# A hybrid attention and expert-retrieval trunk: expert routing of the first step in two parts, a third resident weight block, and a gather ring of 11 rows

### Which function is being tuned?

```python
q = (xt @ w_query).reshape(t, 8, 256)
s1 = einsum('thd,kd->thk', q[..., :128], keys1)      # 128 keys each
s2 = einsum('thd,kd->thk', q[..., 128:], keys2)
top1, idx1 = top_k(s1, 16)
top2, idx2 = top_k(s2, 16)
cand = (top1[..., :, None] + top2[..., None, :])     # 256 per head
best, pos = top_k(cand, 16)
expert_id = ...                                      # idx1 * 128 + idx2, picked by pos
a = gelu(einsum('cd,chkd->chk', x, u[expert_id])) * softmax(best)
y = einsum('chk,chkd->cd', a, v[expert_id])          # 128 rows of u and 128 of v per token
```

### What was edited?

Block 4 (the stick-breaking queries' weights) becomes a third resident block; in step 0 six blocks instead of eight go through the gather ring, which shrinks from 13 rows to 11. Runs of `spread` cover 4 groups instead of 8. In step 0 the first four of the first eight key scores (two heads) are made as soon as two query blocks are there; VectorE routes these two heads completely and signals `s_quarter`, on which the first 32 gathers depend, then routes the other two heads. The dots of step 0 are placed from `g0e` of step 0 to `kvup` of step 1 (before: `g1b` to `head3`), and a new place `turn0` in front of attention takes the turn to `v`.

```diff
--- before.py
+++ after.py
@@ -61,8 +61,8 @@
 NB = len(BLOCKS)
 WSLOTS = 2
 BLOCK_FILLS = ["fq", "fk", "fv", "cc", "sq", "sk", "sv", "wo0", "wo1", "wo2"] + [f"wq{i}" for i in range(6)]
-RES_BLOCKS = [11, 14]
-RING_BLOCKS = [[2, 3, 4, 5], [8, 9, 10, 12]]
+RES_BLOCKS = [4, 11, 14]
+RING_BLOCKS = [[2, 3, 5], [8, 9, 10]]
 RING_HOME = {i: (use, k) for use, row in enumerate(RING_BLOCKS) for k, i in enumerate(row)}
 STREAM = [(n, i) for n in range(DEPTH * TILES) for i in range(NB)
           if i not in RES_BLOCKS and (n or i not in RING_HOME)]
@@ -79,12 +79,12 @@
     return n % TILES + 1
 
 
-R = 13
+R = 11
 G = 4
 GROUPS = PICKS // G
 HALF = PICKS // 2
 QUAD = P // G
-RUN = 8
+RUN = 4
 RUNS = QUAD // RUN
 SPREAD = QUAD - 1 + RUN * QUAD
 
@@ -92,14 +92,15 @@
 HEAD_POINTS = [1, 3, 5, 7, 9, 10, 11, 12, 13, 14, 15]
 
 
-PLACE_NAMES = (["cc", "sq", "sk", "sv", "cum", "kvup"] + ["head1", "head3", "turn"] + [f"head{i}" for i in HEAD_POINTS[2:]]
+PLACE_NAMES = (["cc", "sq", "sk", "sv", "cum", "kvup", "turn0"] + ["head1", "head3", "turn"] + [f"head{i}" for i in HEAD_POINTS[2:]]
                + ["y", "z", "wo0", "wo1", "wo", "ffn"]
                + ["g0" + x for x in "abcdef"] + ["g1" + x for x in "abcd"] + ["last"])
 PLACES = [(n, x) for n in range(STEPS) for x in PLACE_NAMES]
 
 
-PHASES = {m: ((m + 1, "cc") if m else (0, "g1b"), (m + 1, "head3"), (m + 1, "turn"), (m + 1, "turn"), (m + 1, "last"))
-          for m in range(STEPS - 1)}
+PHASES = {m: ((m + 1, "cc"), (m + 1, "head3"), (m + 1, "turn"), (m + 1, "turn"), (m + 1, "last"))
+          for m in range(1, STEPS - 1)}
+PHASES[0] = ((0, "g0e"), (1, "kvup"), (1, "turn0"), (1, "turn0"), (1, "last"))
 TAIL = [m for m in range(STEPS) if m not in PHASES]
 U_AT, V_AT = {p: [] for p in PLACES}, {p: [] for p in PLACES}
 TURN_AT, ADD_AT, SPREAD_AT = {}, {}, {p: [] for p in PLACES}
@@ -203,6 +204,7 @@
         out.append((n, "ncT", "v"))
         out.append((n, "cqT", "v"))
         out += [(n, x, "a") for x in ("qTm", "kTm")]
+        at("turn0")
         for i in range(HEADS):
             out.append((n, f"p{i}", "a"))
             if i == 3:
@@ -373,6 +375,9 @@
         s_best = sem("s_best")
         s_bexp = sem("s_bexp")
         s_ids = sem("s_ids")
+        s_quarter = sem("s_quarter")
+        s_keysq = sem("s_keysq")
+        s_qfull = sem("s_qfull")
         s_gain = sem("s_gain")
         s_row = [sem(f"s_row{i}") for i in range(R)]
         s_dot = sem("s_dot")
@@ -499,7 +504,11 @@
 
             def rows_of_u(m, i):
 
-                if i % (GROUPS // 2) == 0:
+                if m == 0 and i == 0:
+                    pool.wait_ge(s_quarter, 1)
+                elif m == 0 and i == GROUPS // 4:
+                    pool.wait_ge(s_ids, ROUTE_NO[0, 0])
+                elif i % (GROUPS // 2) == 0:
                     pool.wait_ge(s_ids, ROUTE_NO[m, i // (GROUPS // 2)])
                 if m == 0 and i == 0:
                     pool.wait_ge(pa_full, PA.full(0, BLOCK_FILLS[RING_BLOCKS[-1][-1]]))
@@ -627,6 +636,7 @@
                 pe.wait_ge(s_knope, n + 1)
                 transposes(n, "kTm", [k_rows[:, i, :] for i in range(MH)], rows=MD).then_inc(pb_full, 1)
                 rows(n, "kvup")
+                rows(n, "turn0")
                 pe.wait_ge(pb_free["v"], PB.done(n, "ncT"))
                 pe.wait_ge(pa_free["a"], PA.done(n, "kvup"))
                 pe.wait_ge(pb_free["a"], PB.done(n, "kTm"))
@@ -707,10 +717,20 @@
                 rows(n, "ffn")
                 pe.wait_ge(pb_free["a"], PB.done(n, "gT1"))
 
+                def first_scores():
+                    pe.wait_ge(pa_free["a"], PA.done(n, "wq1"))
+                    fill(n, PY, "py", py_free, "ks0")
+                    for k in range(4):
+                        mm = nc.tensor.matmul(yp[:, k * NK:(k + 1) * NK], qT_peer[:, k, :],
+                                              keys_sb[:, k % 2, :],
+                                              start=True, stop=True)
+                    mm.then_inc(s_qfull, 1)
+
                 def key_scores(g):
                     pe.wait_ge(pa_free["a"], PA.done(n, f"wq{3 * g + 2}"))
-                    fill(n, PY, "py", py_free, f"ks{g}")
-                    for k in range(8):
+                    if n or g:
+                        fill(n, PY, "py", py_free, f"ks{g}")
+                    for k in range(0 if n or g else 4, 8):
                         mm = nc.tensor.matmul(yp[:, k * NK:(k + 1) * NK], qT_peer[:, k, :],
                                               keys_sb[:, k % 2, :],
                                               start=True, stop=True)
@@ -720,6 +740,8 @@
                 rows(n, "g0a")
                 cols_T(n, 11, "wq1")
                 rows(n, "g0b")
+                if n == 0:
+                    first_scores()
                 cols_T(n, 12, "wq2")
                 key_scores(0)
                 cols_T(n, 13, "wq3")
@@ -878,6 +900,7 @@
                                pb[0:MD, PB.slot(n, "kTm"), :].rearrange("p (a n) -> p a n", n=P)
                                ).then_inc(pb_free["a"], 1)
                 places(n, "kvup")
+                places(n, "turn0")
 
             def first(n, i):
 
@@ -952,11 +975,15 @@
                     nc.scalar.copy(qT_peer[:, 3 * (i % 3):3 * (i % 3) + w // P, :].rearrange("p a n -> p (a n)"),
                                    pa[:, PA.slot(n, f"wq{i}"), 0:w]).then_inc(pa_free["a"], 1)
 
+                def first_scores():
+                    act.wait_ge(s_qfull, 1)
+                    nc.scalar.copy(key_s[:, 0:4, :].rearrange("p a n -> p (a n)"), yp[:, 0:512]).then_inc(s_keysq, 1)
+
                 def key_scores(g):
                     act.wait_ge(py_full, PY_FULL[n, f"ks{g}"])
 
                     act.wait_ge(s_keysfree, ROUTE_NO[n, g] - 1)
-                    for j in range(2):
+                    for j in range(0 if n or g else 1, 2):
                         link(nc.scalar.copy(key_s[:, 4 * j:4 * j + 4, :].rearrange("p a n -> p (a n)"),
                                             yp[:, j * 512:j * 512 + 512]))
                     act.sem_inc(s_keys, 1)
@@ -1254,45 +1284,64 @@
                             ins = nc.vector.match_replace(out=s, in_to_replace=v[:, a:b], in_values=s, imm_value=GONE)
                         link(ins)
 
-            def routing(n, g):
-                layer = n // TILES
-                rows(n, f"g{g}a")
-                if g == 0:
-                    rows(n, "g0b")
-                dve.wait_ge(s_keys, ROUTE_NO[n, g])
-                best16([key_s[:, k, :] for k in range(8)], [top[:, k, :] for k in range(8)],
-                       [top_i[:, k, :] for k in range(8)])
-                dve.sem_inc(s_keysfree, 1)
-                link(nc.vector.tensor_copy(top_f[:], top_i[:]))
-                rows(n, "g0c" if g == 0 else "g1b")
+            def top_keys(a, b):
+
+                best16([key_s[:, k, :] for k in range(a, b)], [top[:, k, :] for k in range(a, b)],
+                       [top_i[:, k, :] for k in range(a, b)])
+
+            def top_pairs(g, a, b):
+
                 pair = top[:].rearrange("p (h k) n -> p h k n", k=2)
-                for j in range(4):
+                for j in range(a, b):
                     ins = nc.vector.tensor_tensor(cand[:, j, :].rearrange("p (a b) -> p a b", b=TOPK),
                                                   bc(pair[:, j, 0, :], 2, TOPK), bc(pair[:, j, 1, :], 1, TOPK), ALU.add)
                 link(ins)
                 bs = best[:, 4 * g:4 * g + 4, :]
-                best16([cand[:, j, :] for j in range(4)], [bs[:, j, :] for j in range(4)],
-                       [pos[:, j, :] for j in range(4)])
-                flat = pos[:].rearrange("p a n -> p (a n)")
-                nc.vector.tensor_scalar(pos_h[:, 0, :], flat, 4, None, ALU.logical_shift_right)
-                link(nc.vector.tensor_scalar(pos_h[:, 1, :], flat, TOPK - 1, None, ALU.bitwise_and))
-                link(nc.vector.tensor_copy(pos_f, pos_h))
-                rows(n, "g0d" if g == 0 else "g1c")
-
+                best16([cand[:, j, :] for j in range(a, b)], [bs[:, j, :] for j in range(a, b)],
+                       [pos[:, j, :] for j in range(a, b)])
+                flat = pos[:].rearrange("p a n -> p (a n)")[:, a * TOPK:b * TOPK]
+                nc.vector.tensor_scalar(pos_h[:, 0, a * TOPK:b * TOPK], flat, 4, None, ALU.logical_shift_right)
+                link(nc.vector.tensor_scalar(pos_h[:, 1, a * TOPK:b * TOPK], flat, TOPK - 1, None, ALU.bitwise_and))
+                link(nc.vector.tensor_copy(pos_f[:, :, a * TOPK:b * TOPK], pos_h[:, :, a * TOPK:b * TOPK]))
+
+            def pick_ids(n, g, a, b, done):
+                layer = n // TILES
+                at, to = a * TOPK, b * TOPK
                 for k in range(2):
-                    hot = cand[:].rearrange("p a n -> p (a n)").rearrange("p (m i) -> p m i", i=TOPK)
```

(36 more changed lines are left out.)

### What does the profiler show before the change?

One profiled execution on the slowest core, in us unless ns is written; L12 is line 12 of the kernel. 1 busy time (PEld: TensorE's weight loads), 2 busy tenths in 40 slices (PEclk: granted clock), 3 DMA queues, 4 the chain that ended last, 5 costly groups with the idle time before them and its releaser, 6 DMA issues.

```text
span 3201.4 us, 30467 instructions
## 1 busy us (share of the span) xinstructions
PE 1776.7 (55%) x10528; PEld 1030.3 (32%) x10528; DVE 2007.1 (63%) x4869; ACT 346.4 (11%) x883; POOL 1950.8 (61%) x2064
## 2 busy tenths in 40 slices
PE   8734488425883378721786227842578337850055
PEld 6623236302452135411253113631236213420011
DVE  1398725885278952889237982488627795199800
ACT  2200110002100031000200012100210003100000
POOL 1046664666656765567655667566665676667775
PEclk8766589757997589955798658976689657975576
DMA  8189999999999999999999999999999999999998
GB/s 333 35 320 400 409 411 405 413 410 409 410 401 412 409 396 413 410 411 410 401 414 407 411 409 406 400 413 411 406 407 410 412 409 384 411 366 410 410 410 342
DMA packets 315479, 1253.83 MB, mean 392 GB/s; under 512 B 35520, under 2 KB 36544, under 8 KB 300480
## 3 DMA queue, kind: packets, MB, share of 16 engines
q0 software_dynamic: 294912, 1073.87, 84.6%
q1 hardware_dynamic: 20416, 178.02, 13.5%
HBM read 1249.66 MB, written 2.10 MB: 391 GB/s over the span
## 4 chain that ended last, share of the span: by engine, by line
DMA 35%; DVE 23%; PE 20%; POOL 15%; issue 6%; ACT 1%; POOLq 0%; SPq 0%; DVEq 0%; ACTq 0%
DMA ring<-in_v_dram,ids_T 18%; DMA ring<-in_u_dram,ids 16%; DVE ring L1337 15%; POOL ring L521 11%; PE acc L762 7%; PE pa L563 6%; POOL ring L509 4%; PE pa L574 3%; PE pb L543 1%; DVE top_i L1250 1%; DVE scr L1254 1%; DVE pos L1250 1%; DVE scr L1287 1%; PE yp L666 1%; DVE best L1247 1%
## 5 line engine op out<-in xcount | busy, mean ns | idle before, releaser
L509 POOL DMA_INDIRECT ring<-in_u_dram,ids x1024 | 965.4, 943 | 631.6 <-DVE dots L1337 218.9
L521 POOL DMA_INDIRECT ring<-in_v_dram,ids_T x1024 | 974.0, 951 | 598.6 <-PE acc L762 318.7
L1337 DVE CUSTOM_DVE_ANT_0 ring<-ring,acc 128x1024 f32<-128x1024 f32 x1024 | 1207.0, 1217 | 72.6 <-DMA ring<-in_u_dram,ids 52.3
L762 PE MATMUL acc<-ring,spread 128*32 128x512 f32 x4096 | 610.5, 723 | 316.0 <-DMA ring<-in_v_dram,ids_T 315.8
L563 PE MATMUL pa<-hT,w_ring 128*128 128x128 f32 x2640 | 332.3, 289 | 21.7 <-DVE scr L1094 14.7
L762 PEld LDWEIGHTS acc<-ring,spread 128*32 128x32 f32 x4096 | 133.1, 121 | 649.0 <-issue 643.1
L563 PEld LDWEIGHTS pa<-hT,w_ring 128*128 128x128 f32 x2640 | 323.1, 204 | 52.6 <-issue 43.2
L574 PE MATMUL pa<-w_ring,hT 128*128 128x384 f32 (+1 forms) x704 | 231.8, 483 | 10.0 <-DMA w_ring<-in_w_blocks_dram 9.3
L543 PE MATMUL pb<-consts,scr 128*128 128x128 f32 (+1 forms) x600 | 129.4, 346 | 190.6 <-DVEq L1143 125.5
L641 PE MATMUL pa<-kT_fox,qT 64*128 64x128 f32 (+3 forms) x96 | 68.5, 815 | 289.7 <-DVE nmax L1159 282.8
L1247 DVE MAX8 top<-scr 128x8 f32<-128x128 f32 x256 | 52.6, 278 | 255.1 <-ACTq L962 254.5
(11 more groups left out here) (148 smaller groups left out, 1715.2 us busy)
## 6 DMA issues: line engine op xcount, KB each, us to landing
w_ring<-in_w_blocks_dram SPq DMA_DIRECT2D x82, 1536.0 KB, 9.3
w_ring<-in_w_blocks_dram SPq DMA_DIRECT2D x22, 1024.0 KB, 8.1
ring<-in_u_dram,ids POOLq DMA_INDIRECT x1024, 13.7
ring<-in_v_dram,ids_T POOLq DMA_INDIRECT x1024, 9.7
ring<-in_w_blocks_dram SPq DMA_DIRECT2D x6, 1536.0 KB, 17.7
w_res<-in_w_blocks_dram SPq DMA_DIRECT2D x4, 1536.0 KB, 14.0
x_all<-in_x_dram SPq DMA_DIRECT2D x4, 512.0 KB, 18.3
ring<-in_w_blocks_dram SPq DMA_DIRECT2D x2, 1024.0 KB, 13.3
```

The lines of the kernel that those rows point to most:

```text
L509: pool.indirect_dma_start(out=ring[:, slot_of(k), :], out_offset=None, in_=u_d, in_offset=bass.IndirectOffsetOnAxis(ap=ids[:, i * G + j:i ...
L521: pool.indirect_dma_start(out=ring[:, slot_of(k), :], out_offset=None, in_=v_d, in_offset=bass.IndirectOffsetOnAxis(ap=ids_T[:, i * G + j: ...
L762: mm = nc.tensor.matmul(acc[j * QUAD:(j + 1) * QUAD, c * 512:c * 512 + 512], spread[:, q % 2, j, first:first + QUAD], ring[:, slot_of(v_no ...
L1337: nc.vector.tensor_tensor_reduce(row, row, acc[:], 1.0, 0.0, ALU.mult, ALU.add, dots[:, i * G + j:i * G + j + 1]).then_inc(s_dot, 1)
```

### What were the times without the change?

| | before |
|---|---|
| time, median of 3 (range) | 3203.83 us (3203.66 to 3205.5) |
| span of the profiled execution | 3201.4 us |
| TensorE busy | 1776.7 us (55%) |
| VectorE busy | 2007.1 us (63%) |
| GpSimd busy | 1950.8 us (61%) |
| moved by DMA | 1253.83 MB |
| gathers of `u`, 1024, GpSimd busy | 965.4 us, 943 ns each |
| gathers of `v`, 1024, GpSimd busy | 974.0 us, 951 ns each |
| dots, 1024, VectorE busy | 1207.0 us, 1217 ns each |

### Faster or slower?

Change in run time: +1.7%.

The changed kernel takes 3258.16 us (median of 4, 3253.58 to 3262.88) against 3204.66 us for the kernel before, run beside it: ratio 1.0166, interval 1.0154 to 1.0179. It is 53.5 us slower. The profiled executions took 3252.3 and 3201.4 us.

The account below looks back on a forecast made before the run. The DMA engines were taken to set the pace from about 177 us on. From 3204 us, 23 for fewer bytes and 13 for earlier gathers came off and 8 for the smaller ring went on: 3176 us, range 3162 to 3194.

Parts of the forecast that it names:

- What bounds the kernel: From about 177 us to the end the 16 DMA engines set the pace; before that they idle.
- The bytes: Block 4 resident, loaded twice instead of eight times: 9.4 MB less in steps 1, 2, 3, 5, 6, 7; 23 us gained.
- The ring: Gathers of V: 11 rows leave 7 behind TensorE's four-row release instead of 9; 2.6 us less bridged, 8 us over seven steps.
- weights would fill the gaps: In TensorE's pauses, weights fill some of the gaps, so the smaller ring was counted at 8 us over seven steps.
- counter case: Seven V phases, about 24 pauses each, a quarter idling DMA 2.6 us more: 44 us, about 3212 us; slower: 0.06.
- The head start: Step 0: first gather near 156 instead of 175.42; 11 rows, 14 us brought forward, counted as 13 with VectorE nearly full.
- Runs of 4 groups in `spread`: Spread runs of 4 still leave four groups, about 20 us, to make the next one; nothing charged.

### Why was the prediction wrong?

The forecast was 3176 us (3162 to 3194), faster with a chance of 0.87, built as 3204 less 23 less 13 plus 8. The kernel took 3258.2 us against 3204.7 us. The main cause of the measured slowdown is the gather ring: **with the ring cut from 13 to 11 rows in the kernel before, and only the order of step 0's weight blocks fitted to it, the kernel took 3261.8 us against 3204.5 us, 57 us more.** The parts are +57.3 (ring of 11), -2.1 (`spread` in runs of 4, within noise), -20.7 (third resident block, from two kernels that differ by it and by the length of the runs) and +15.9 us (routing of step 0 in two parts, its dots with the rows of `u` placed earlier, and a new place of the turn to `v`, from which on the sums of `v` are placed). Their sum is +50.4 us; the whole change measured +53.5 us, so little is left for an interplay of the parts.

- **What bounds the kernel** was right: from the first gather to the end the DMA engines set the time, at 404 to 414 GB/s when fed. Whatever leaves them idle is lost for good.
- **The bytes** were right: the third resident block was taken for 23 us (9.4 MB at 410 GB/s) and is worth about 21 us, to within a few us. The bytes fell from 1253.83 to 1244.39 MB.
- **The ring** was the term that failed. The mechanism was named correctly: two rows fewer shorten by 2.6 us the pause of TensorE that the ring bridges, and a gather of `v` does land 7.1 us after its issue instead of 9.7. But the ring was charged at 8 us, three such losses in the whole run, and costs 57. The step that failed is that weights would fill the gaps. They do not: of 138 single microseconds in the `v` phases that moved less than 80% of 411 GB/s (61 before), 107 had no transfer of weights starting in them. Time less bytes at 411 GB/s, weights included, grows in the `v` phases from 38 to 82 us, as much as 17 losses of 2.6 us, and it grows in the `u` phases too, from 12 to 26 us, which the sum had left out altogether. The cost is also far from proportional. With 12 rows the kernel took 3215.2 us, 10.7 us more, and the next row cost 46.6 us. The forecast's own counter case (2.6 us lost in a quarter of 168 pauses) named the right danger and gave a slower kernel a chance of only 0.06, but its sum is wrong: a quarter of 168 is 42, and 42 times 2.6 us is 109 us and not 44, which would have made the kernel take 3277 us and not 3212. That the 44 us lie next to the 43 us that the `v` phases did lose is luck. There are fewer pauses than it assumed, 119 in the eight `v` phases before, some 15 in each and not 24.
- **The head start** was the second term that failed. It was counted as 13 us gained. The first gather did go out 20 us earlier (155.1 against 175.4 us), but the `u` phase of step 0 is limited by VectorE, which has to route six of the eight heads and take 128 dots in it. The dots placed earlier (early dots) pushed back the numbers of the other four heads from 237 to 270 us, and the DMA engines fell to 239 GB/s from 240 to 280 us (387 before) while VectorE was busy 39.2 of 40 us. The first gather of `v` went out at 363.6 us, and at 363.7 us before. The forecast had read "38.56 of 40 us" for VectorE and drew only 1 us from it.
- **The new place of the turn to `v`** was not in the sum at all, and it costs 16 us. It puts the first heads of step 1's attention into the stretch in which TensorE must also release rows. With the ring, blocks and runs of before and only the new routing, early dots and new turn, the kernel took 3220.4 us; with the turn, the sums and the end of the dots put back behind head 3, and the early start of the dots kept, it took 3204.1 us. The `v` phase of step 0 went from 217.5 us at 374 GB/s to 198.3 us at 410 GB/s. The lower clock of TensorE may have a part in it that was not separated: from 390 to 400 us it was granted 0.50 with the early turn, and 1.00 with the turn put back.
- **Runs of 4 groups in `spread`** were rightly charged nothing: 3202.3 us by themselves, against 3204.5 us.

The Trainium skill, on its page "Perfetto Trace Analysis", section "Optimization Strategy", reads repeated gaps on the engine that should be saturated as a possible lack of SBUF for the next tile, the buffer count among the causes. This case's traces agree. The DMA engines are that engine, and their rate in the `v` phase of step 1 falls from 406 to 402 to 392 GB/s as the ring goes from 13 to 12 to 11 rows. The same page of the Trainium skill, in "Summary: the profiler window per engine type", says that for a DMA issued by GpSimd the profiled interval is the making of descriptors and hides the movement of data. The trace agrees here too: a gather of `v` occupies GpSimd for 0.95 us in every kernel and lands 7 to 10 us after issue, so the shorter queue shows in the landing time and not in the length of the issue.

What stays open: with the ring of 13 rows, the early dots kept and the turn put back, step 1's first gather of `u` goes out at 557.8 us against 563.8 before, 6 us ahead, and the end is not earlier (3203.3 against 3201.4 us in the profiled executions). The `v` phase of step 1 took 204.0 us there instead of 199.7. Which placement inside that phase eats the lead was not tried. Nor was a third resident block with 12 or 13 rows.

### What carries over to other kernels?

Where the DMA engines are the limit, the depth of the buffer that feeds them can be worth more than the bytes that its room could save elsewhere. Here 8 KB per partition taken from the ring cost 57 us, and the 12 KB block that they helped to pay for gave back 21 us. Size such a ring by the consumer's longest pauses against the queue left behind them, and measure one row less before trusting two. Starting transfers earlier gained nothing here, as the consumer of that stretch had no time to spare (39.2 of 40 us busy): look at that first. And see whether a phase in which an engine must release buffers would be moved onto that engine's own dense work; here that cost 16 us.

### What was not expected of the hardware?

The loss per row is strongly curved: 10.7 us for the first row taken away, 46.6 us for the second, although each shortens the queue by about one row (landing 9.7, 8.1, 7.1 us). What bends it was not tried. TensorE releases four rows at a time, and 12 rows are three whole groups where 11 are not, which may have a part in it; a ring of 8 rows would tell more. The full rate itself did not depend on the depth: with 11 rows the windows in which the queue stays fed still read 409 to 414 GB/s, as before.

TensorE's clock in heads 0 to 3 was not expected either. These are the same score product of two heads, four heads apart, in the timeline of the kernel with the new routing and turn and the ring of before (start, us):

```profile
385.26 0.70 PE L651 MATMUL pa<-kT_fox,qT 64*128 64x256 f32 x2
...
400.38 1.22 PE L651 MATMUL pa<-kT_fox,qT 64*128 64x256 f32 x2
```

The granted clock was 0.84 from 380 to 390 us and 0.50 (1.2 of 2.4 GHz) from 390 to 400 us, although TensorE was busy 10.00 of the latter 10 us. In the kernel before it was 0.53 from 380 to 390 us, with TensorE busy 7.37 us, and 1.00 from 390 to 410 us. So the sums of step 0 met the heads at half speed with the early turn. What made the clock fall was not tried.
